# Leaving out 180 TensorE products whose results nobody reads, in three attention loops and a chunked scan

**Profiler page.** The page is one execution under the profiler, slowest core; times in us unless marked ns, Lnnn a source line. Parts: engine busy times, 40 slices in busy tenths (PEclk is TensorE's granted clock), DMA queues, the critical chain, the costliest instruction groups (busy, mean ns, idle before and its releaser), DMA issues.

```text
span 2442.7 us, 24979 instructions
## 1 busy us (share of the span) xinstructions
PE 2216.3 (91%) x10157; PEld 1822.3 (75%) x10157; DVE 1124.8 (46%) x1648; ACT 811.1 (33%) x1145; POOL 127.5 (5%) x115
## 2 busy tenths in 40 slices
PE   6799988999999998998994898788999999999986
PEld 5787777977887787887784667576888778787875
DVE  3742554573343566266343725554344444234235
ACT  4463633323232343133231233343223243123132
POOL 0000000100000000000001950000000000000000
PEclk9899999999999999999997759899999999999998
DMA  3102012102232232332335102222232222223221
GB/s 123 57 10 87 18 52 78 52 1 82 91 104 86 82 91 87 103 87 78 95 85 125 40 1 61 69 69 69 87 104 96 95 69 88 102 87 99 91 95 52
DMA packets 166976, 186.09 MB, mean 76 GB/s; under 512 B 5199, under 2 KB 130382, under 8 KB 166862
## 3 DMA queue, kind: packets, MB, share of 16 engines
q1 hardware_dynamic: 162568, 174.96, 22.6%
q0 software_dynamic: 1712, 4.73, 1.3%
q10 hardware_dynamic: 2582, 4.80, 0.6%
HBM read 179.76 MB, written 4.72 MB: 76 GB/s over the span
## 4 chain that ended last, share of the span: by engine, by line
PE 74%; DVE 9%; ACT 4%; another core or an unknown queue 2%; issue 1%; ACTq 0%; DVEq 0%
PE ps L306 22%; PE ps L307 21%; PE ps L308 21%; PE ps L398 2%; PE ps L416 2%; DVE arena L2060 2%; PE ps L407 1%; DVE WL L1460 1%; PE ps L301 1%; PE ps L381 1%; ACT arena L1048 1%; PE ps L607 1%; ACT WH L1019 1%; PE ps L579 1%
## 5 line engine op out<-in xcount | busy, mean ns | idle before, releaser
L1460 DVE TENSOR_TENSOR WL<-W,WH 128x2048 fp32r<-128x2048 f32 (+2 forms) x168 | 378.4, 2253 | 661.2 <-ACT WH L1019 653.5
L306 PE MATMUL ps<-HH,WH 128*128 128x512 f32 x1416 | 557.4, 394 | 49.4 <-DVE WL L1460 40.1
L307 PE MATMUL ps<-HL,WH 128*128 128x512 f32 x1416 | 554.5, 392 | 0.0
L308 PE MATMUL ps<-HH,WL 128*128 128x512 f32 x1416 | 554.3, 391 | 0.0
L1019 ACT ACTIVATE WH<-W 128x2048 fp32r<-128x2048 f32 (+2 forms) x168 | 315.1, 1877 | 531.7 <-PE ps L308 416.9
L306 PEld LDWEIGHTS ps<-HH,WH 128*128 128x128 f32 x1416 | 268.1, 189 | 109.1 <-DVE WL L1460 46.0
L308 PEld LDWEIGHTS ps<-HH,WL 128*128 128x128 f32 x1416 | 268.0, 189 | 56.5
L307 PEld LDWEIGHTS ps<-HL,WH 128*128 128x128 f32 x1416 | 268.1, 189 | 55.4 <-issue 0.2
L306 PE MATMUL ps<-WH,arena_r 128*128 128x512 f32 (+1 forms) x616 | 245.3, 398 | 25.0 <-DVE arena_r L1920 12.5
L307 PE MATMUL ps<-WL,arena_r 128*128 128x512 f32 (+1 forms) x616 | 244.1, 396 | 0.0
L308 PE MATMUL ps<-WH,arena_r 128*128 128x512 f32 (+1 forms) x616 | 243.8, 396 | 0.0
(11 more groups left out here) (307 smaller groups left out, 2472.1 us busy)
## 6 DMA issues: line engine op xcount, KB each, us to landing
W<-in_w_in_dram SPq DMA_DIRECT2D x51, 1024.0 KB, 5.2
W<-in_w_ff_dram SPq DMA_DIRECT2D x32, 1024.0 KB, 5.2
W<-in_ffn_w_up_dram SPq DMA_DIRECT2D x44, 512.0 KB, 4.7
W<-in_w_gate_dram SPq DMA_DIRECT2D x16, 1024.0 KB, 5.0
W<-in_ffn_w_down_dram SPq DMA_DIRECT2D x10, 1024.0 KB, 5.0
W<-in_w_out_dram SPq DMA_DIRECT2D x8, 1024.0 KB, 5.0
W<-in_w_branch_dram SPq DMA_DIRECT2D x8, 1024.0 KB, 5.0
W<-in_w_br_ssm_dram SPq DMA_DIRECT2D x4, 1024.0 KB, 5.0
```

The costliest lines, as they stand in the source:

```text
L306: pe.matmul(out_, st[0], mv[0], start=first, stop=False)
L307: pe.matmul(out_, st[0], mv[1], start=False, stop=False)
L308: return pe.matmul(out_, st[1], mv[0], start=False, stop=last)
L1460: dve.tensor_tensor(WL[:, j % 2, 0:n], W[:, j % RING, 0:n], plain(WH[:, j % 2, 0:n]), ALU.subtract).then_inc(slab_lo, 1)
```

**Old kernel.**

- time, median of 3 runs: 2446.94 us (2443.38 to 2455.95)
- the profiled execution's own time: 2444.62 us, span 2442.7 us
- mean granted TensorE clock: 0.938 of full speed
- TensorE products (PE): 2216.3 us busy, 91% of the span, 10157 instructions
- TensorE weight loads (PEld): 1822.3 us, 75%
- VectorE (DVE): 1124.8 us, 46%
- ScalarE (ACT): 811.1 us, 33%
- GpSimd (POOL): 127.5 us, 5%
- line 301, `keep_clock`: 180 products, median 393 ns of one, starts from 123.6 to 1374.2 us

**Reference program.**

```python
def blocked_attention(q, k, v, bias_mask):          # mla and fox: 8 heads, 512 positions
    ...
        s = jnp.einsum('bqhd,bkhd->bhqk', q_blk, k).astype(jnp.float32) * scale
        p = jax.nn.softmax(bias_mask(i, s), axis=-1).astype(v.dtype)
        return jnp.einsum('bhqk,bkhd->bqhd', p, v)
...
def ssd_scan(x, dt, A, Bm, Cm):                      # 16 heads of 64, 2 groups, state 128
    ...
    cb = jnp.einsum('bcign,bcjgn->bcijg', Cc, Bc)
    y_diag = jnp.einsum('bcijg,bcijgh,bcjghp->bcighp', cb, decay, xdt)
    decay_to_end = jnp.exp(a_cum[:, :, -1:] - a_cum)
    states = jnp.einsum('bcjgn,bcjgh,bcjghp->bcghpn', Bc, decay_to_end, xdt)
    ...
    _, h_in = lax.scan(step, h0, (jnp.moveaxis(states, 1, 0), jnp.moveaxis(chunk_decay, 1, 0)))
    ...
    y_off = jnp.einsum('bcign,bcghpn,bcigh->bcighp', Cc, h_in, jnp.exp(a_cum))
    return (y_diag + y_off).reshape(Bsz, L, H, P).astype(x.dtype)
...
def band_chunk_attention(q, k, v, rel_bias):
    ...
        sc = jnp.einsum('blhd,bmhd->bhlm', qc, kc, preferred_element_type=f32) * scale + bias[None]
        ...
        pw = jax.nn.softmax(sc, axis=-1)
        return jnp.einsum('bhlm,bmhd->blhd', pw.astype(vc.dtype), vc)
```

**Modification.** The five numbers of `KEEP` become 0, so `keep_clock` issues nothing. All else in the program stays.

```diff
-KEEP = {"scores": 16, "weights": 4, "mix": 8, "state": 8, "chunk": 8}
+KEEP = {"scores": 0, "weights": 0, "mix": 0, "state": 0, "chunk": 0}
```

**Estimate beforehand.** TensorE was taken to set the pace: removed work about -18 us gives 2429 us at unchanged clock; half clock in two loops, +90 us, gives about 2535 us, in one 2490 us. Forecast 2515 us, range 2430 to 2550 us.

**Outcome.** The edit cost 2.1% of the run time.

The changed kernel takes 2499.22 us (2496.33 to 2499.88, 4 runs) against 2445.52 us before on the same chip: a ratio of 1.0209, 95% interval 1.0178 to 1.0239. It is 53.7 us slower. The profiled spans, 2497.0 and 2442.7 us, differ by 54.3 us.

What follows compares the result with a forecast made beforehand.

Steps and rivals of the forecast that it cites:

- two fallen loops: First and second attention loops both at half clock, up to 45 us each, +90 us: about 2535 us.
- 2490 us for one: Only one of the first two attention loops at half clock: kernel time about 2490 us.
- In the loops, removing the products frees a microsecond or so in each of the first two and nothing in the third.: First two attention loops: scores start about 1.2 us earlier; third: TensorE idles 8.89 us for ScalarE anyway, nothing gained.
- An idle gap ahead of a loop lowers the clock, and a busy loop does not lift itself.: First two attention loops: roughly 2.4 us idle ahead drops the clock to 0.50, which stays, up to 45 us each.
- The first loop falls too.: First attention loop, some 48 us long: half clock behind roughly 2.4 us of idle, adding up to 45 us.
- In the scan, loss and gain about cancel.: Scan: leaving out 120 products (about 29 us) credited 15 us; slowing of its own 50 us of products about cancels it.
- In the scan an idle gap lowers the clock.: Scan before the change: behind a 2.06 us idle gap, sixteen products took 3.52 us, against 2.05 us at full clock.

**Why the prediction of a slower kernel held, and which of its steps missed.**

The main cause of the 53.7 us is TensorE's granted clock, in two places. In the second attention loop it fell from 1.00 to 0.50 (2.4 to 1.2 GHz) about 2 us behind a 2.83 us gap ahead of the first scores, and came back only some 2 us before the loop's end, while the engine was busy throughout: 82.60 us instead of 45.46 us, +37.1 us. In the scan its mean went from 0.91 to 0.58: +16.1 us. With only the 16 products ahead of the second loop's scores put back, the kernel took 2458.77 us; with only the scan's 120 put back, 2482.01 us (2449.99 us before on the same chip as these two).

The size of the forecast, 2515 us, was in part luck. It stood between 2535 us for two fallen loops and 2490 us for one. One loop fell, and 16 us in the scan, forecast as nothing, brought the measured time up to 2499 us.

Step by step:

- *In the loops, removing the products frees a microsecond or so in each of the first two and nothing in the third.* This held in the main: the first loop's scores came 2.7 us earlier, more than the 1.2 us forecast, the second's 0.9 us more. In the third loop nothing was won, as its transposes wait for ScalarE either way (idle 8.89 us before, 12.86 us after).
- *An idle gap ahead of a loop lowers the clock, and a busy loop does not lift itself.* This held for the second loop, with 37 us against the up to 45 us forecast.
- *The first loop falls too.* This missed: the loop took 45.42 us after and 45.46 us before, and with it up to 45 us of the forecast loss did not come. Its gap was put at 2.4 us, because ScalarE was busy until about 126.1 us. But 1.28 us of that was the load of the activation table for the softmax, which the scores do not wait for. These are ScalarE's rows of the kernel before:

```profile
122.28 2.55 ACT L1092 ACTIVATE arena<-ps,gq 96x512 f32<-96x512 f32 x4 [0.17 <-PE ps L430]
124.85 1.28 ACT L1076 ACT_TABLE_LOAD   x1
```

The copies end at 124.83 us, and the gap after the change was 1.14 us, with the clock at 1.00 throughout. A second error lay beneath: the third loop, which stays at 0.50, was taken as the model of all three. With the first loop's gap lengthened to 3.62 us its clock did fall, but was back at 1.00 some 3 us later, and the loop took only 1.3 us more. With the same longer gap and its scores cut from 96 to 64 rows, it stayed at 0.50 and took 94.95 us. In turn the second loop, with its scores widened from 66 to 128 rows and the same gap, never fell (45.36 us, the kernel 2458.72 us). So in these loops the gap and narrow score products act together.

- *In the scan, loss and gain about cancel.* This missed by 16 us, and by the size of the loss. Leaving the products out won about 18 us there, near the 15 us forecast. But the remaining products, at the lower clock, took about 34 us longer, where a loss of about the same 15 us had been set. The waits for VectorE grew from 5.1 to 18.2 us, but in places that left-out products had filled before: the room between TensorE's other products there was 22.05 us before and 18.19 us after.
- *In the scan an idle gap lowers the clock.* The trace does not bear this out as the only way. After the change the clock fell at about 497.9 us although TensorE had been recorded busy throughout since 470 us at least; just ahead stood sixteen products that contract over 16 rows. That these narrow products brought it down fits the runs on the loops, but no run changed them.

The remaining 4.7 us of the difference came behind the scan, 3.8 of them in the third loop: its last 18 recorded products with the values took 2.12 us before and 3.94 us after the change, so the clock had come back earlier before. It was not tried what set that moment.

The Trainium skill, "TensorE: Matmul & The Clock Gate", Part 1 (The HAM clock gate), has the low clock as the state of an engine that has been idle and says that activity releases it; the two levels in these traces, 0.50 and 1.00, agree, and the second loop shows besides that an engine recorded as busy throughout can stay at 0.50 for 78 us.

**What to carry to other kernels.**

A product whose result nobody reads can be worth many times its own time (16 products of 3.9 us were worth 37 us in the second loop): ask what the engine would do in its place, and at which clock the next stage would then start. Read the length of a gap from the instruction that ends the wait (here the last copy), not from the busy share of the releasing engine, which may be loading a table. And where two loops look alike, do not carry the clock of one over to the other before comparing the shapes of their products: here, behind a gap, loops with 96 or 128 contracted rows recovered or never fell, and those with 64 or 66 stayed at half speed for most of the loop.

**What the runs showed of the hardware.**

- A loop that holds 1.00 need not be able to bring it back: the second loop after the change, busy all through, stayed at 0.50 for 78 us; 16 products put in at its step 8 lifted it within 6 us, and it then held 1.00 to its end.
- A fall needs no idle gap: in the scan after the change the clock went from 1.00 to 0.50 at about 497.9 us, with TensorE recorded busy throughout from 470 us on.
- The clock was held across the gap ahead of the second loop by 32 recorded passes of 64 columns (3.68 us) as well as by 16 products of 512 columns (3.90 us): 2458.80 and 2458.77 us.
- The transposes of the heads, 128-row products with the identity, brought the clock from 0.50 to 1.00 by themselves ahead of the second loop (after the change, 0.50 in the window 257 to 258 us, 1.00 from 259 us on, with nothing else on TensorE). The kernel issues them with `pe.transpose`, and the trace records one pass for each. The Trainium skill, "TensorE: Matmul & The Clock Gate", Part 4 (PE-mode transpose), says that the full clock does not engage for the transpose mode; for these transposes the trace shows otherwise, and the measurement decides.
- At the same clock of 0.50, a score product of 64 rows kept TensorE about 0.19 us longer than one of 66 rows, at every width, from its start to the start of the next group: 0.73 against 0.54 us at 128 columns, 2.00 against 1.81 us at 512. Over 32 steps that is 6 of the 12 us by which a fallen loop of 64 rows (94.95 us) is longer than one of 66 rows (82.60 us). The reason was not tried.
